# Two half-size indirect row fetches a pick in a PEER expert layer, in place of one

### What is the reference?

```python
def chunk(tc):                                   # 128 tokens
    q = (tc @ wq).reshape(PEER_CHUNK, PEER_HEADS, 2, PEER_QDIM // 2)
    s = jnp.einsum('thpd,hpkd->thpk', q, keys)
    ...                                          # e: 8 heads x 16 expert numbers a token, g: their softmax
    act = gelu(jnp.einsum('thkd,td->thk', u[e], tc))          # u[e]: one row of 1024 a pick
    return jnp.einsum('thk,thkd->td', g * act, v[e])          # v[e]: one row of 1024 a pick
```

### What does the change do?

The two halves of a row lie in two arrays, `u_in` and `v_in`, and each pick has two indirect transfers of 4 KB a token, issued by GpSimd one after the other. Each half has its own semaphores. The u half of a slot is filled again when VectorE's dot product of pick m - 8 is done, the v half when TensorE is done with it. VectorE waits for the u half only, and TensorE now waits for the v half too. In SBUF the rows lie where they lay.

```diff
@@ build
-        rows_in = [sem(f"rows_in{i}") for i in range(SLOTS)]
+        u_rows_in = [sem(f"u_rows_in{i}") for i in range(SLOTS)]
+        v_rows_in = [sem(f"v_rows_in{i}") for i in range(SLOTS)]
@@ TensorE, peer
                 for n in range(PICKS):
                     tt, q = n // HK, n % SLOTS
+                    pe.wait_ge(v_rows_in[q], 16 * ((r * PICKS + n) // SLOTS + 1))
                     pe.wait_ge(diag_ready, r * PICKS + n + 1)
@@ GpSimd
                         if m >= SLOTS:
+                            pool.wait_ge(dot_done, m - SLOTS + 1)
+                        nc.gpsimd.indirect_dma_start(
+                            out=row(q)[:, 0:D], out_offset=None, in_=u_in,
+                            in_offset=bass.IndirectOffsetOnAxis(ap=index[:, n:n + 1], axis=0)).then_inc(u_rows_in[q], 16)
+                        if m >= SLOTS:
                             pool.wait_ge(row_used, m - SLOTS + 1)
                         nc.gpsimd.indirect_dma_start(
-                            out=row(q), out_offset=None, in_=experts_in,
-                            in_offset=bass.IndirectOffsetOnAxis(ap=index[:, n:n + 1], axis=0)).then_inc(rows_in[q], 16)
+                            out=row(q)[:, D:2 * D], out_offset=None, in_=v_in,
+                            in_offset=bass.IndirectOffsetOnAxis(ap=index[:, n:n + 1], axis=0)).then_inc(v_rows_in[q], 16)
@@ VectorE, peer
-                    dve.wait_ge(rows_in[q], 16 * (m // SLOTS + 1))
+                    dve.wait_ge(u_rows_in[q], 16 * (m // SLOTS + 1))
@@ arrays
-        "experts_in": expert_rows(a["peer_u"], a["peer_v"]),
+        "u_in": a["peer_u"].reshape(DEPTH * KEYS * KEYS, D),
+        "v_in": a["peer_v"].reshape(DEPTH * KEYS * KEYS, D),
```

More of the change, by code:

```diff
@@ L137, with build @@
 K_IDENT, K_ONES, K_IOTA, K_ROT, K_ZERO, K_MASK, K_ALL = 0, 128, 256, 384, 512, 640, 1152
-def build(nc, x_in, small_in, lambda_in, const_in_dram, rope_in, bias_in, stream_in, experts_in, out):
+def build(nc, x_in, small_in, lambda_in, const_in_dram, rope_in, bias_in, stream_in, u_in, v_in, out):
     fp32 = mybir.dt.float32
@@ L1420, in weight_stream @@
     return pairs(out)
-def expert_rows(u, v):
-    return np.concatenate([u, v], axis=2).reshape(DEPTH * KEYS * KEYS, 2 * D)
 def bias_tiles(rpb):
```

### What does the profiler show before the change?

One profiled execution on the slowest core, in us unless ns is written; L12 is line 12 of the kernel. 1 busy time (PEld: TensorE's weight loads), 2 busy tenths in 40 slices (PEclk: granted clock), 3 DMA queues, 4 the chain that ended last, 5 costly groups with the idle time before them and its releaser, 6 DMA issues.

```text
span 3514.3 us, 30763 instructions
## 1 busy us (share of the span) xinstructions
PE 2871.8 (82%) x10436; PEld 1538.9 (44%) x10436; DVE 1880.4 (54%) x3948; ACT 1169.7 (33%) x3263; POOL 743.8 (21%) x793
## 2 busy tenths in 40 slices
PE   8899989986877777786877777779998738777777
PEld 1586568782222222272222222268687712222222
DVE  0336953269444444469444444443864775444444
ACT  1324742231333333341333333342653213333333
POOL 0000000001433333301433333300000023333332
PEclk9999999988999999988999999989999869999999
DMA  7422012237999999937999999922134059999997
GB/s 271 168 84 72 7 60 88 93 108 265 420 422 421 421 421 422 409 109 278 422 421 421 421 421 422 394 93 98 41 108 168 25 237 422 421 421 421 421 422 304
DMA packets 134364, 972.36 MB, mean 277 GB/s; under 512 B 15040, under 2 KB 15168, under 8 KB 16576
## 3 DMA queue, kind: packets, MB, share of 16 engines
q0 software_dynamic: 112464, 813.22, 55.9%
q1 hardware_dynamic: 21456, 154.50, 12.8%
q10 hardware_dynamic: 288, 2.69, 0.2%
HBM read 969.30 MB, written 1.05 MB: 276 GB/s over the span
## 4 chain that ended last, share of the span: by engine, by line
DMA 41%; PE 34%; DVE 18%; ACT 5%; issue 2%; ACTq 0%; POOL 0%; SPq 0%; DVEq 0%; POOLq 0%
DMA peer<-experts_in,peer 41%; PE ps L438 7%; PE ps L707 7%; PE ps L440 7%; PE ps L439 7%; DVE peer L1341 3%; PE ps L456 2%; DVE wt_lo L1022 2%; PE ps L591 1%; DVE stat L1137 1%; DVE peer L1251 1%; DVE peer L1257 1%; PE ps L475 1%; ACT wt_hi L760 1%; DVE peer L1258 1%
## 5 line engine op out<-in xcount | busy, mean ns | idle before, releaser
L707 PE MATMUL ps<-rows_low,peer 128*128 128x512 f32 x1536 | 765.2, 623 | 307.9 <-ACT peer L959 307.9
L707 PE MATMUL ps<-peer 128*128 128x512 f32 x1536 | 759.0, 617 | 194.6 <-ACT peer L959 194.5
L1341 DVE CUSTOM_DVE_ANT_0 rows_low<-rows_low,peer 128x1024 f32<-128x1024 f32 x384 | 469.8, 1225 | 478.0 <-DMA rows_low<-experts_in,peer 478.0
L1341 DVE CUSTOM_DVE_ANT_0 peer<-peer 128x1024 f32<-128x1024 f32 x384 | 469.8, 1225 | 475.5 <-DMA peer<-experts_in,peer 475.5
L707 PEld LDWEIGHTS ps<-rows_low,peer 128*128 128x128 f32 x1536 | 265.1, 191 | 805.4 <-ACT peer L959 555.1
L952 ACT ACTIVATE peer<-peer 128x1 f32<-128x1 f32 x768 | 155.8, 203 | 1335.5 <-DVE peer L1341 1335.5
L994 POOL DMA_INDIRECT rows_low<-experts_in,peer x384 | 368.3, 959 | 982.9 <-PE ps L707 612.8
L707 PEld LDWEIGHTS ps<-peer 128*128 128x128 f32 x1536 | 261.1, 189 | 691.9 <-ACT peer L959 502.4
L994 POOL DMA_INDIRECT peer<-experts_in,peer x384 | 363.6, 947 | 569.3 <-PE ps L707 561.5
L1022 DVE TENSOR_TENSOR wt_lo<-ring,wt_hi 128x2048 fp32r<-128x2048 f32 x98 | 224.5, 2291 | 332.8 <-ACT wt_hi L760 332.5
L959 ACT ACTIVATE peer<-peer 128x128 f32<-128x128 f32 x768 | 296.4, 386 | 1.0
(11 more groups left out here) (150 smaller groups left out, 2964.3 us busy)
## 6 DMA issues: line engine op xcount, KB each, us to landing
ring<-stream_in SPq DMA_DIRECT2D x146, 1024.0 KB, 5.0
rows_low<-experts_in,peer POOLq DMA_INDIRECT x384, 15.5
peer<-experts_in,peer POOLq DMA_INDIRECT x384, 15.5
att<-bias_in POOLq DMA_DIRECT2D x16, 256.0 KB, 3.0
peer<-stream_in POOLq DMA_DIRECT2D x3, 1024.0 KB, 5.2
x<-x_in ACTq DMA_DIRECT2D x1, 2048.0 KB, 10.1
out<-peer SPq DMA_DIRECT2D x1, 1024.0 KB, 3.9
const<-const_in ACTq DMA_DIRECT2D x1, 576.0 KB, 4.0
```

Of the source, the lines that this page charges most:

```text
L707: last = mm(ps[:, 4 + 2 * tt + d, :], diag[:, q, :], row(q)[:, D + 512 * d:D + 512 * (d + 1)], start=(n % HK == 0), stop=(n % HK == HK - 1))
L1341: v.tensor_tensor_reduce(out=row(q)[:, 0:D], in0=row(q)[:, 0:D], in1=h_tok[:, n // HK, :], scale=1.0, scalar=0.0, op0=ALU.mult, op1=ALU.ad ...
```

### How fast was the old version?

| | us |
|---|---|
| median of 3 runs | 3516.36 (3515.79 to 3517.42) |
| the profiled execution | 3516.11 |
| its span in the trace | 3514.3 |

### Did it help?

Change in run time: +1.7%.

| | us |
|---|---|
| before, median of 4 runs | 3516.56 (3515.79 to 3517.42) |
| after, median of 4 runs | 3577.60 (3570.54 to 3580.84) |
| after / before | 1.0172, 95% interval 1.0157 to 1.0187 |
| the profiled execution of after | 3575.27, span 3573.5 |

The account below looks back on a forecast made before the run. The prediction took full DMA engines at 421 GB/s as the bound, with GpSimd coming level or binding after the change; 744 x 0.105 us = 78 us, less 4 us, on 3516 us gave 3590 us, range 3520 to 3690 us.

Parts of the forecast that it names:

- The transfers are the bound, and equal bytes can't go faster.: Expert stages: 16 DMA engines always busy at 421 GB/s, about 2.485 us a pick; at 1 MB a pick the pace can't rise.
- A second issue isn't cheaper for its half-size rows, and two take 2.48 us.: GpSimd: an issue takes 0.94 us, set by 128 indices rather than bytes, and starts every 1.24 us where nothing is awaited.
- GpSimd becomes the bound with 2.59 us a pick, as one issue in eight is longer.: GpSimd in expert stages: 1.297 us an issue makes up to 2.59 us against 2.485 us, +78 us over 744 refilled picks.
- Smaller packets and more records can only cost DMA time.: DMA engines: records below 512 B double, rows come in twice as many half-size packets; a cost without a size.
- Longer issues beside a full queue, up to 2.75 us a pick.: GpSimd: issues of 1.54 us once, then 0.94 us, could give +197 us or 3710 us, left outside the range.
- All that the early u can give is the end of each stage, 4 us.: Ends of the three expert stages: last u row lands before last v row, saving about one 1.2 us dot product each.

### Why was the prediction right in time and half wrong in mechanism?

The main cause of the 61 us is that the DMA engines, which were full before and are full after, move rows in packets of 4 KB at 409 GB/s and rows of 8 KB at 421 GB/s. A smaller cause is a hold: an issue of GpSimd that starts while VectorE's dot product reads both of its inputs from SBUF lasts until 0.82 us after that dot's end. ScalarE can copy the tokens' features into PSUM, so that the dot has one SBUF input, and then the hold is gone. With that done the changed kernel still took 3563 us, at 409 GB/s and with GpSimd waiting for free slots. The kernel before, with the features in PSUM too, took 3514 us, and 3523 us at 420 GB/s when each pick also got a second indirect issue, of 64 bytes for 2 tokens. The parts, from the medians of these runs:

| | us |
|---|---|
| a second issue a pick, with its completion records (3523.3 - 3514.4) | 9 |
| rows in packets of 4 KB (3563.0 - 3523.3); this step also holds the early refill of u and the two arrays | 40 |
| VectorE's hold on GpSimd, now nearly without slack (3577.6 - 3563.0) | 15 |

They add up to 63 us, as they start from 3514.4 us and not from 3516.6 us. By the ratios to the kernel before in each set of runs (1.0172 and 1.0136) the last part is 13 us. The parts hold in this order: the packets were priced without the hold. What the hold costs when the transfers aren't full is another number. With 512 of the 1024 columns fetched it made a pick 2.70 us instead of 2.50 us, and two issues a pick with 8 KB packets and the hold left in place were not run.

- **"The transfers are the bound, and equal bytes can't go faster."** Right. The engines count as fully busy before and after (1.01 and 1.03 of their time).
- **"A second issue isn't cheaper for its half-size rows, and two take 2.48 us."** Right in the size: an issue takes 0.94 us with 8, 4 or 2 KB a token, and two a pick, undisturbed and with the DMA engines at 0.73, took 2.50 us. But the reason given, that the 128 indices set the length, is not what the runs show. With 64 indices an issue took 0.89 us, and 0.88 us for 2 tokens of 64 bytes, so nearly all of it is there whatever the number of indices.
- **"GpSimd becomes the bound with 2.59 us a pick, as one issue in eight is longer."** This is the step that failed, and that the time came out in the range is in part luck. 2.59 us was close to the 2.57 us measured, for another reason: 1.05 MB a pick at 409 GB/s are 2.56 us. The long issue of the eight was no property of GpSimd: it started while a VectorE operation with two SBUF inputs ran, and waited for its end. Without that hold GpSimd needs 2.48 to 2.50 us and outruns the transfers. The chain of waits of the kernel after names GpSimd (40%) all the same; with the hold gone it names the transfers with 27% and GpSimd with 15%. My reading is that the hold feeds back: when the transfers fall behind, the dots come later against the issues, the u issue starts inside a dot and grows from 0.94 to 1.02 us, and GpSimd is slowed to just the pace of the transfers. What is shown of it is that, with the hold gone, GpSimd's spare time came back and the rate stayed.
- **"Smaller packets and more records can only cost DMA time."** Right in sign, but the prediction gave it no price, and it was the largest term. At 1.05 MB a pick, 420 GB/s are 2.50 us and 409 GB/s are 2.56 us; over the 744 refilled picks that step makes 50 us. The 40 us measured for it are this less what the change gives at the start and the end of each stage (the last point below). The Trainium skill, page "DMA: Bandwidth & Descriptors", section "Why small descriptors are slow (HBM only)", gives a fixed cost of about 3 cycles a packet beside one cycle for each 32 bytes, and 32 bytes of metadata a descriptor. By the 3 cycles alone 4 KB packets should lose about 1.1% (131/128 against 259/256), and with one more cycle for the metadata 1.5%, both estimates from that page; the runs show 2.6%, and the measurement decides.
- **"Longer issues beside a full queue, up to 2.75 us a pick."** The long issues were there, but not because of a full queue. With 512 of the 1024 columns fetched, and DMA engines at 0.67, they were longer than with all of them (2.70 us a pick, 3650 us). The 2.75 us itself has no working behind it: the long and the plain issue that it was read from make 1.54 + 0.94 + 0.60 = 3.08 us.
- **"All that the early u can give is the end of each stage, 4 us."** Right for the ends, and the starts were overlooked. In the traces the last matmul of a stage ends 4.0 us after the last row landed before, and 2.8 us after it in the changed kernel: 3 x 1.2 us. At the start of a stage all 8 slots are full and no row is fetched until one of them, or its u half, comes free. The kernel before issues the first refill 6.2 us after the first dot product, the changed one after 1.5 us (the first two lines are of the kernel before, the others of the one after):

```profile
1651.45 1.22 DVE L1341 CUSTOM_DVE_ANT_0 rows_low<-rows_low,peer 128x1024 f32<-128x1024 f32 x1
1657.66 1.54 POOL L994 DMA_INDIRECT rows_low<-experts_in,peer  x1 [25.02 <-PE ps L707]
...
1670.09 1.22 DVE L1348 CUSTOM_DVE_ANT_0 rows_low<-rows_low,peer 128x1024 f32<-128x1024 f32 x1
1671.59 1.68 POOL L996 DMA_INDIRECT rows_low<-u_in,peer  x1 [6.60 <-DVE peer L1348]
```

With the u half made to wait for TensorE too, the first refill came after 6.2 us again and the kernel took 3585 us, 8 us more. Its stages still ended 2.8 us after the last row, so the 8 us don't hold the 3.5 us of the ends; they stand between medians whose intervals just touch. Starts and ends together are worth about 11 us, an estimate from these two (8 + 3.5), and 50 - 11 us is near the 40 us measured for the packets.

In the profiled executions of the changed kernel with and without the hold (3575 and 3562 us), most of the difference sits in the third stage: from the first dot to the end of the last it took 657 us against 648, the other two 650 against 648. The changed kernel fell behind in the first 100 us or so, with v issues inside dots; first its timeline, then the stretch of it and that of the kernel with the features in PSUM:

```profile
2935.67 1.23 DVE L1348 CUSTOM_DVE_ANT_0 rows_low<-rows_low,peer 128x1024 f32<-128x1024 f32 x1 [2.16 <-DMA rows_low<-u_in,peer]
...
2935.86 1.85 POOL L1001 DMA_INDIRECT peer<-v_in,peer  x1 [0.30 <-issue]
...
2900.00:3010.00 110.00, 84.07 (x176) 31.06 (x175) 50.15 (x84) 33.04 (x126) 84.95 (x78) 0.99 0.96 360
```

```profile
2900.00:3010.00 110.00, 87.92 (x186) 32.10 (x184) 51.38 (x84) 33.69 (x129) 82.84 (x90) 1.00 1.02 404
```

360 against 404 GB/s over 110 us are about 12 us of transfers (110 x 44 / 409); a part of that is that this stage began 5 us later there. Which stage suffers is not fixed: in the kernel with the early refill undone it was the first (659 us against 652 in the other two). That may be why the changed kernel's runs spread over 10 us and those with the PSUM operand over 2 us, as the hold depends on where the dots happen to lie.

### What carries over to other kernels?

Where the DMA engines are full, splitting a gather to free its parts earlier buys only the starts and ends of the stages (some 11 us here) and pays for smaller packets over all of their length: 8 KB to 4 KB a row cost 2.6% of the rate (50 us). A GpSimd issue that is longer than its fellows is to be laid beside VectorE's timeline before it is called a queue or a cost of the issue; where PSUM has room, an operand there takes the hold away at no cost that shows (3514.4 us against 3515.6 us in the kernel before). And when a chain of waits blames an engine that works back to back beside DMA engines that are full too, relieve one of the two and see whether the rate moves.

### What did the runs show of the hardware that was not expected?

- An indirect issue that starts inside a VectorE `tensor_tensor_reduce` or `tensor_tensor` with two SBUF inputs ends about 0.82 us after that operation does; beside `max` and `tensor_reduce` it kept 0.94 us. The longest with 128 indices took 2.75 us, beside a `tensor_tensor` of 128x2048. The Trainium skill, page "SBUF — State Buffer", section "Who interferes with whom", says that a VectorE instruction with two SBUF inputs contends with a GpSimd instruction that reads SBUF, and one with at most one SBUF input doesn't unless it runs in a 2-port mode, as a cast can. The traces agree: with two SBUF inputs 1.00 to 2.75 us, with the operand in PSUM 0.94 us, and beside a cast of 128x512 from SBUF 1.04 to 1.06 us. The same section tells of a probe in which `tensor_tensor` did not stall a DMA; for the indirect issues here the measurement decides, and it did. An issue that started just before a dot kept its 0.94 us.
- Two transfers of 64 partitions each, which read the same rows, moved 229 GB/s with DMA engines that count as fully busy, where one of 128 moved 421 GB/s.
- Fetching half the bytes made the kernel 72 us slower than fetching all (3650 us in one run, against 3578 us), since more of GpSimd's issues then fell into dots: with the dot's operand in PSUM it took 3498 us.
